# Delta-rule values convolved by token through HBM, and inverse factors turned on VectorE before their store

## What was changed

The values no longer take `convturn`, `convtap` and the turns of `dv`. They stay with tokens on partitions: `vout` stores a group's values in HBM behind three rows of zeros, `vshift` reads them back shifted by one, two and three tokens, `vrows` broadcasts the taps' rows to all partitions, and `vtap` multiplies and adds on VectorE. The multiplication by beta is then one pass in place. The factors `ck` are transposed in blocks of 32x32 by VectorE and stored in runs of 32 numbers by four transfers instead of number by number in one. In the tail, the first three quarters' sums are added ahead, and two of every four stores are issued by ScalarE.

```diff
+    def token_conv(g, slot):
+        s = END[f"dz{g}"] + 1
+        put(slot, "kept", f"dv{g}")
+        put(slot + 1, "vout", g)
+        put(s - 5, "vrows", g, 1)
+        put(s - 3, "vshift", g, 1)
+        put(s - 2, "vtap", g, 0)
+        put(s - 0, "vtap", g, 1)
+        put(s + 10, "vrows", g, 0)
+        put(s + 12, "vshift", g, 2)
+        put(s + 15, "vtap", g, 2)
+        put(s + 16, "vshift", g, 3)
+        put(s + 19, "vtap", g, 3)
+        put(s + 21, "convsilu", f"dv{g}")
...
-        for key in (f"dk{g}", f"dq{g}", f"dv{g}"):
+        for key in (f"dk{g}", f"dq{g}"):
             if key != "dk0":
                 kept_conv(key, END[key])
+        token_conv(g, END[f"dv{g}"])
...
-        put(s + 36, "dv", g, 0), put(s + 36, "dv", g, 1)
+        put(s + 36, "dv", g)
...
         def cout(g):
             w.wait_ge(*at("dve:dss:ck", g))
-            e.dma_start(c_dram[g].rearrange("n p -> p n"), stat(NT * HB, "ck", g),
-                        allow_slow_non_contiguous=True).then_inc(sem("dma:cout"), 16)
+            for b in range(NSUB):
+                e.dma_start(c_dram[g][:, b * SUB:(b + 1) * SUB], stat(SUB, "turned ck", g)[b * SUB:b * SUB + NT * HB, :]
+                            ).then_inc(sem("dma:cout"), 16)
...
-            for n, scaled in ((0, "act:tail:b0"), (3, "dve:tail:b3"), (2, "dve:tail"), (1, "act:tail")):
+            for n, scaled in ((3, "dve:tail:b3"), (2, "dve:tail")):
...
-        def dv(g, i):
-            w.wait_ge(*at("dve:convsilu", f"dv{g}"))
-            p, y = open_bank("dv", g, i), blk("y", f"dv{g}")
-            for h in range(HB):
-                m = turn(p[:, h * P:(h + 1) * P], y[:, h * T + i * P:h * T + (i + 1) * P])
-            m.then_inc(sem("pe:dv"))
...
+        def vrows(g, z):
+            c = 2 * DN_W + g * NC
+            load(claim("taps", g, z).rearrange("p (j n) -> p j n", j=2),
+                 a["dn_conv_w"][0, 2 * z:2 * z + 2, c:c + NC].unsqueeze(0).broadcast_to([P, 2, NC]), f"dma:vrows{z}")
+
+        def vout(g):
+            w.wait_ge(*at("act:kept", f"dv{g}"))
+            w.wait_ge(*at("dve:kept", f"dv{g}"))
+            load(s_dram[g, CONV - 1:CONV - 1 + T, :].rearrange("(t p) n -> p t n", p=P),
+                 by_tile(blk("raw", f"dv{g}")), "dma:vout")
+
+        def vshift(g, j):
+            w.wait_ge(*at("dma:vout", g))
+            w.wait_ge(sem("dma:zero_rows"), 16)
+            load(by_tile(claim("shifted", g, j)),
+                 s_dram[g, CONV - 1 - j:CONV - 1 - j + T, :].rearrange("(t p) n -> p t n", p=P), f"dma:vshift{j}")
...
+            for n, scaled in ((0, "act:tail:b0"), (1, "act:tail")):
+                w.wait_ge(*at(scaled, i))
+                load(out[0, i * P:(i + 1) * P, n * NC:(n + 1) * NC], part(blk("x2", n), i), "dma:store")
...
+        def vtap(g, z):
+            y = claim("y", f"dv{g}") if z == 0 else blk("y", f"dv{g}")
+            if z == 0:
+                w.wait_ge(*at("dma:vrows1", g))
+                w.wait_ge(*at("act:kept", f"dv{g}"))
+                w.wait_ge(*at("dve:kept", f"dv{g}"))
+                tt(by_tile(y), by_tile(blk("raw", f"dv{g}")), over(tap_row(g, 0), 1, NT), ALU.mult).then_inc(sem("dve:vtap"))
+            else:
+                S = by_tile(blk("shifted", g, z))
+                w.wait_ge(*at("dve:vtap", g, z - 1))
+                w.wait_ge(*at(f"dma:vrows{1 if z == 1 else 0}", g))
+                w.wait_ge(*at(f"dma:vshift{z}", g))
+                after(tt(S, S, over(tap_row(g, z), 1, NT), ALU.mult))
+                tt(y, y, blk("shifted", g, z), ALU.add).then_inc(sem("dve:vtap"))
...
             after(tt(ck, rk, beta, ALU.mult))
-            ts(nck, ck, -1.0, ALU.mult).then_inc(sem("dve:dss:ck"))
+            ts(nck, ck, -1.0, ALU.mult)
+            e.transpose(stat(SUB, "turned ck", g), stat(SUB, "ck", g)).then_inc(sem("dve:dss:ck"))
...
-        def dv(g, i):
-            bv, hb = claim("bv", g), stat(NT * HB, "hb", g)
-            w.wait_ge(*at("pe:dv", g, i))
-            tt(heads(bv, i), by_head(bank("dv", g, i)), over(hb[:, i * HB:(i + 1) * HB], 2, P), ALU.mult
-               ).then_inc(sem("dve:dv"))
+        def dv(g):
+            y, hb = units(blk("y", f"dv{g}")), stat(NT * HB, "hb", g)
+            w.wait_ge(*at("dve:convsilu", f"dv{g}"))
+            w.wait_ge(*at("dve:dss:ck", g))
+            tt(y, y, over(hb, 2, P), ALU.mult).then_inc(sem("dve:dv"))
...
         def tail(i):
...
             if i == 0:
+                w.wait_ge(*at("act:sqsum", "r4", 2))
+                after(e.tensor_reduce(rest, acc("r4")[:, :, 0:3], AX, ALU.add))
+                ts(rest, rest, 1.0 / D, ALU.mult, EPS, ALU.add)
...
-            after(e.tensor_reduce(total[:, i:i + 1], acc("r4")[:, i, :], AX, ALU.add))
-            ts(total[:, i:i + 1], total[:, i:i + 1], 1.0 / D, ALU.mult, EPS, ALU.add).then_inc(sem("dve:tail"))
+            stt(total[:, i:i + 1], acc("r4")[:, i, 3:4], 1.0 / D, rest[:, i:i + 1], ALU.mult, ALU.add).then_inc(sem("dve:tail"))
```

More of the change, by code:

```diff
@@ L379 @@
     "scalars": ("gate0", "gate1", "gate2", "fsum", "rel0", "rel1"),
-    "conv": ("convturn", "convtap", "convsilu"),
+    "conv": ("convturn", "convtap", "convsilu"), "vconv": ("vrows", "vout", "vshift", "vtap"),
     "delta": ("dnorm", "dss", "drhs", "ddecay", "dmask", "dsc", "dinv", "dT", "dX", "dY", "dv", "du0",
@@ L401 @@
 for _engine, _names in {
-        "pe": "cols0 cols xturn gate1 fsum rel1 convturn dnorm dsc dX dv du0 dbu du1 do dout chan mdec mscore "
+        "pe": "cols0 cols xturn gate1 fsum rel1 convturn dnorm dsc dX du0 dbu du1 do dout chan mdec mscore "
               "mturn mnum mout ggate2 gsum gscore gkend gstate go gout alog aturn apv fturn",
@@ L405 @@
                "ggabs ggexp ggln gkend gsq gout aexp aturn apv fturn",
-        "dve": "cols xturn kept silu gate0 gate2 fsum rel0 rel1 convtap convsilu dsc dT dX dv dbu do "
+        "dve": "cols xturn kept silu gate0 gate2 fsum rel0 rel1 vtap convtap convsilu dsc dT dX dv dbu do "
                "dgate mdec mm mden mgate mgated yb yhalf ya yres x1w gload ggate0 ggate2 ggate3 gscore ggated anorm res2 res4 fact "
@@ L449, in block_table @@
             n = number_of(key) if key not in ("gq", "gk") else 0
-            last = {"dk": ("pe:convturn", key, 2), "dq": ("pe:convturn", key, 2), "dv": ("pe:convturn", key, 2),
+            last = {"dk": ("pe:convturn", key, 2), "dq": ("pe:convturn", key, 2),
                     "mv": ("pe:mnum", n), "gv": ("pe:go", n), "av": ("pe:apv", n, 3)}
-            live(("raw", key), ("kept", key), last.get(kind, ("pe:chan", key, 2)))
+            if kind == "dv":
+                live(("raw", key), ("kept", key), ("dve:vtap", n, 0), ("dma:vout", n))
+                live(("y", key), ("vtap", n, 0), ("pe:du1", n))
+                for z in range(1, CONV):
+                    live(("shifted", n, z), ("vshift", n, z), ("dve:vtap", n, z), home=NBLK + 7)
+                for z in range(2):
+                    live(("taps", n, z), ("vrows", n, z), ("dve:vtap", n, 1 if z else 3), home=NBLK + 3)
+            else:
+                live(("raw", key), ("kept", key), last.get(kind, ("pe:chan", key, 2)))
+        if kind in ("dk", "dq"):
+            live(("y", key), ("convtap", key, 0), ("pe:dsc", n, 5))
         if kind in ("dk", "dq", "dv"):
-            live(("y", key), ("convtap", key, 0), ("pe:dv", n, 1) if kind == "dv" else ("pe:dsc", n, 5))
             live(("th", key), ("convsilu", key), ("dve:convsilu", key))
@@ L477, in block_table @@
         live(("X", g), ("dinv", g), ("pe:dY", g, 128))
-        live(("bv", g), ("dv", g, 0), ("pe:du1", g))
         live(("u", g), ("du0", g), ("pe:do", g, 1))
@@ L525, in bank_table @@
     same = {"cols0": "dve", "cols": "dve", "fsum": "dve", "rel1": "dve", "dnorm": "act", "dsc": "dve",
-            "dX": "dve", "dv": "dve", "du0": "act", "dbu": "dve", "du1": "act", "do": "dve", "dout": "act",
+            "dX": "dve", "du0": "act", "dbu": "dve", "du1": "act", "do": "dve", "dout": "act",
             "chan": "act", "mdec": "dve", "mturn": "act", "mout": "act", "gscore": "dve",
@@ L586, in settle @@
         free = [h for h in range(homes) if h not in kept and (h not in now or done(now[h]) < start)]
-        if row[3] is not None:
+        if row[3] is not None and row[3] >= homes:
+            h = row[3]
+            assert h not in now or done(now[h]) < start, ("taken", row[0], now[h])
+        elif row[3] is not None:
             assert row[3] in free, ("taken", row[0], now[row[3]])
@@ L625, in _build @@
     gt = sb("gate_work", [P, 10, 2, 48])
-    sm = sb("stats", [P, 900])
+    sm = sb("stats", [P, 1120])
     gb = sb("gate_bias", [P, 48])
@@ L637, in _build @@
     t_dram = nc.dram_tensor("delta_inverses", (4, 2 * HB * NSUB, SUB, SUB), F32, kind="Internal").ap()
+    s_dram = nc.dram_tensor("before_convolution", (4, CONV - 1 + T, NC), F32, kind="Internal").ap()
     line_dram = nc.dram_tensor("rel_line", (AT_H, 2 * T), F32, kind="Internal").ap()
@@ L669, in at @@
```

(59 more changed lines are left out.)

## The program it belongs to

```python
def _causal_conv_silu(x, w):
    kw = w.shape[0]
    s = x.shape[1]
    xp = jnp.pad(x, ((0, 0), (kw - 1, 0), (0, 0)))
    y = sum(w[j].astype(jnp.float32) * xp[:, j:j + s] for j in range(kw))
    return jax.nn.silu(y)

# in _hybrid_layer
    qkv = _causal_conv_silu(dn_qkv, dn_conv_w)
    dq, dk_, dv_ = jnp.split(qkv, 3, axis=-1)
    dq = _l2norm(_heads(dq, DN_HEADS))
    dk_ = _l2norm(_heads(dk_, DN_HEADS))
    dv_ = _heads(dv_, DN_HEADS)
    beta = jax.nn.sigmoid(dn_b).transpose(0, 2, 1)
    ...
    h_b = _gated_delta_chunkwise(dq, dk_, dv_, beta, g)
```

## Where the time went without the edit

| | |
|---|---|
| median of three runs | 2355.34 us (2354.68 to 2355.84) |
| profiled execution, its own time | 2355.34 us |
| its span | 2353.5 us |
| TensorE busy | 2342.0 us, 100% |
| VectorE busy | 1430.4 us, 61% |
| ScalarE busy | 1180.2 us, 50% |
| GpSimd busy | 260.2 us, 11% |
| moved by DMA | 430.80 MB, 183 GB/s |

### Its profile

How to read it: one execution, slowest core, us unless ns; L and a number is a source line. 1 busy time by engine, 2 the same in 40 slices (tenths; PEclk the granted TensorE clock), 3 DMA queues, 4 the chain that set the end, 5 groups by cost and what they waited for, 6 DMA issues and landing times.

```text
span 2353.5 us, 28332 instructions
## 1 busy us (share of the span) xinstructions
PE 2342.0 (100%) x11368; PEld 1928.9 (82%) x11368; DVE 1430.4 (61%) x1708; ACT 1180.2 (50%) x1688; POOL 260.2 (11%) x344
## 2 busy tenths in 40 slices
PE   9999999999999999999999999999999999999998
PEld 7888888888888888888888778788888888888887
DVE  6655665675566555665865556576555455457775
ACT  6544454554445444555645455565444444445664
POOL 0063005306300530000000010000000000000000
PEclk9999999999999999999999999999999999999999
DMA  6565457546545754765675554466656655655554
GB/s 218 192 182 170 145 185 185 174 144 178 169 147 182 184 180 161 233 201 193 214 238 162 164 170 144 143 212 217 195 181 191 192 188 184 193 195 190 191 192 143
DMA packets 241425, 430.80 MB, mean 183 GB/s; under 512 B 32276, under 2 KB 36637, under 8 KB 241294
## 3 DMA queue, kind: packets, MB, share of 16 engines
q1 hardware_dynamic: 228240, 413.45, 54.9%
q10 hardware_dynamic: 13054, 15.54, 2.2%
HBM read 423.66 MB, written 5.29 MB: 182 GB/s over the span
## 4 chain that ended last, share of the span: by engine, by line
PE 99%; ACT 0%; issue 0%; DVE 0%; ACTq 0%; POOLq 0%; POOL 0%; DVEq 0%
PE gemm L1352 30%; PE gemm L1354 30%; PE gemm L1353 30%; PE side L944 3%; PE side L1042 1%; PE side L1275 0%; PE side L1290 0%; PE side L1314 0%; PE side L1101 0%; PE side L1046 0%; PE side L1244 0%; PE side L1158 0%; PE side L1149 0%; PE side L1087 0%; PE side L1067 0%
## 5 line engine op out<-in xcount | busy, mean ns | idle before, releaser
L1779 DVE TENSOR_TENSOR weight_lo<-weight_raw,weight_hi 128x1024 fp32r<-128x1024 f32 x776 | 963.5, 1245 | 732.8 <-ACT weight_hi L1380 730.6
L1380 ACT ACTIVATE weight_hi<-weight_raw 128x1024 fp32r<-128x1024 f32 x780 | 821.4, 1056 | 846.9 <-PE gemm L1354 819.7
L1352 PE MATMUL gemm<-weight_hi,x_hi 128*128 128x512 f32 x2368 | 937.7, 396 | 0.0
L1354 PE MATMUL gemm<-weight_hi,x_lo 128*128 128x512 f32 x2368 | 922.8, 390 | 0.0
L1353 PE MATMUL gemm<-weight_lo,x_hi 128*128 128x512 f32 x2368 | 922.0, 389 | 0.0
L1352 PEld LDWEIGHTS gemm<-weight_hi,x_hi 128*128 128x128 f32 x2368 | 444.7, 188 | 97.2 <-issue 7.9
L1354 PEld LDWEIGHTS gemm<-weight_hi,x_lo 128*128 128x128 f32 x2368 | 444.4, 188 | 94.2
L1353 PEld LDWEIGHTS gemm<-weight_lo,x_hi 128*128 128x128 f32 x2368 | 445.0, 188 | 88.8 <-issue 0.5
L1352 PE MATMUL gemm<-weight_hi,lhs_hi 128*128 128x512 f32 x736 | 287.1, 390 | 0.0
L1354 PE MATMUL gemm<-weight_hi,lhs_lo 128*128 128x512 f32 x736 | 286.4, 389 | 0.0
L1353 PE MATMUL gemm<-weight_lo,lhs_hi 128*128 128x512 f32 x736 | 286.3, 389 | 0.0
(11 more groups left out here) (200 smaller groups left out, 1017.4 us busy)
## 6 DMA issues: line engine op xcount, KB each, us to landing
weight_raw<-in_w_in_dram SPq DMA_DIRECT2D x206, 1024.0 KB, 5.1
weight_raw<-in_w_out_dram SPq DMA_DIRECT2D x48, 1024.0 KB, 5.1
weight_raw<-in_w_gate_dram SPq DMA_DIRECT2D x44, 1024.0 KB, 5.2
weight_raw<-in_w_up_dram SPq DMA_DIRECT2D x44, 1024.0 KB, 5.2
weight_raw<-in_w_down_dram SPq DMA_DIRECT2D x44, 1024.0 KB, 5.0
arena<-rel_line ACTq DMA_DIRECT2D x8, 384.0 KB, 6.3
weight_raw<-in_w_in_dram SPq DMA_DIRECT2D x4, 512.0 KB, 6.8
arena<-delta_blocks ACTq DMA_DIRECT2D x16, 128.0 KB, 5.3
```

The costliest lines, as they stand in the source:

```text
L1352: e.matmul(pair[i][:, :], xh[:, s], wh, start=first, stop=False)
L1354: m = e.matmul(pair[i][:, :], xl[:, s], wh, start=False, stop=last)
L1380: return e.activation(o, i, ACT.Copy, scale=scale)
L1779: return e.tensor_tensor(o, x, y, op)
```

## A guess before measuring

The prediction took TensorE to bound the kernel, busy 100% of the span: 2355.3 - 7.0 (turns) - 0.3 (tail) = 2348.0 us. It gave 8 times in 10 between 2346.3 and 2351.5 us, and 0.85 for faster by over 0.2%.

## Measured

Slower: a run takes 1.1% more time than it did.

The kernel after takes 2381.32 us (median of four runs, 2380.65 to 2384.58) beside 2355.41 us before: a ratio of 1.0113, 95% interval 1.010 to 1.0126. It is slower by 26 us.

What follows compares the result with a forecast made beforehand.

Steps and rivals of the forecast that it cites:

- TensorE bounds the kernel and work taken off it counts in full: Whole span: TensorE busy 100%; 64 turns fewer in `convturn` and `dv` were to save 7.0 us.
- a pair of passes, 2.4 us, fits into the lead of three slots: VectorE's weight splits: made three slots ahead, about 2.7 us a slot, they were to leave room for 2.4 us of passes.
- VectorE's passes cost their own time and nothing on GpSimd: VectorE, 61% busy: eight passes of 1.22 us a group, less work dropped, were to add 2.8 us a group.
- a late shifted copy could cost 12 us and give 2360 us: Opposite case: `vtap` holds up weight splits, three waits a group outlasting the lead by 1 us each; slower by over 0.2%: 0.06.
- the factors' new writing costs nothing: Factors' stores: coarser ones were to free DMA time for which TensorE was not waiting; no cost was counted.
- The tail, 0.3 us by estimate: Behind the last matmul: reduction and scaling become one operation, two engines issue the last stores; 0.3 us saved, an estimate.

## Review

### Why the forecast of 2348 us was wrong

**The main cause of the 26 us.** The values' convolution became passes of 1.2 us over 128x1024 on VectorE with both inputs in SBUF, and two of the places where they were put had no room. VectorE must split each half of the weights before TensorE can use it (a slot is one such half). One pair of passes stood in front of the scale factors' chain, after which the next weight half had come only 0.3 us before TensorE needed it: four waits of 3.0 us. Of each, 2.4 us go when the pair is moved and 0.6 us stay, which is what the transposition of the factors makes alone. The others ran during GpSimd's substitution and made it 4.0 to 5.1 us longer, 35.8 to 38.8 us having become 39.8 to 43.4. A load on ScalarE's queue in the even groups and a step queued on GpSimd in the odd ones wait for its end: TensorE waited 5.3, 4.5, 1.6 and 1.6 us. Behind five of these waits TensorE ran at half clock for 3.4 us, another 8.2 us. Together 33 us, against 7.5 us gained.

With the passes moved to other slots, together with their loads and the SiLU, and nothing of the change taken back, the kernel took 2354.1 us instead of 2381.3. With the first two taps alone moved it took 2368.8 us (one run) and the waits of 3.0 us fell to 0.6 to 0.7 us; with the others alone moved it took 2370.9 us (one run), the substitution fell to 35.5 and 35.2 us in the even groups, and the waits of 5.3 and 4.5 us to 0.4 and 0.2 us. So the placement is shown as the cause. That the odd groups' waits of 1.6 us come from the substitution is read from the trace alone: in all these kernels it stayed at 42.6 us or more there, and the waits at 0.9 us or more. Even with all passes moved the gain of 7.5 us did not show, as 6.9 us of short waits remain, 3.1 us of them where the transposition stands.

**That TensorE bounds the kernel and work taken off it counts in full: held.** The eight places where turns went are 0.85 to 1.25 us shorter each, 7.5 us in all, where 7.0 us were forecast.

**That a pair of passes, 2.4 us, fits into the lead of three slots: the step that failed.** It took the lead as whole everywhere, since TensorE did not wait before. A wait of zero doesn't say how much is left. Four slots behind a group's last projection it was 0.3 us, and VectorE's timeline before the change showed it: a wait of 2.95 us for GpSimd and four slow operations on eight columns, with no split between 119.1 and 125.1 us. The busy share of 61% that the forecast leaned on averages this away.

**That VectorE's passes cost their own time and nothing on GpSimd: failed too.** The forecast had 2.8 us more a group, 11 us in all; VectorE's busy time rose by 22.8 us, and by 14.7 us with the passes moved. Part of it is time in which its own operations were held up by GpSimd: three passes took 3.4 us instead of 1.2. That GpSimd, busy for 11% of the span, holds up others through its result while it inverts was not considered. The kernel before showed it already: the substitution's short operations took 1.1 to 1.4 us instead of 0.3 when a split had started ahead of them.

**That a late shifted copy could cost 12 us and give 2360 us: right in the link, wrong in the cause.** Passes did hold up the splits, but none for a landing: VectorE idled 0.4 us in all before the 35 passes of this form. The half clock, a quarter of what was lost, was in no term.

**That the factors' new writing costs nothing: missed by a small size.** Alone on the kernel before it took 2358.4 us beside 2355.9, an interval that just includes no change, but with four new waits of 0.6 to 0.7 us in the trace: a transposition of 0.2 us made the split lose a race with a GpSimd operation that it had won by 0.02 us. The times alone do not show it; the waits do.

**The tail, 0.3 us by estimate: open.** From the last matmul's start to the end it was 8.8 us before and 8.2 us after. But with the same tail and the passes moved it was 8.8 us again, so the 0.6 us are not shown to come from the change.

### What to carry to other kernels

Where the bounding engine never waits, read the slack before adding work to its suppliers: for the place in question, the time at which a weight half is ready against the time at which it is used, not the busy share. When work goes to VectorE with both inputs in SBUF, look for what GpSimd does beside it, and whether someone waits for the end of that. A saving of 7.5 us can be there in full and be lost four times over to placement; comparing the shift of the bounding engine's stream slot by slot shows gain and loss apart.

### What the runs showed of the hardware

- A GpSimd operation of about 50 columns took 0.3 us alone and 1.2 to 1.3 us beside a VectorE pass over 128x1024 with two SBUF inputs. It goes both ways, and who starts first wins: a weight split took 1.21 us when it started 0.02 us ahead of a GpSimd operation, and 2.01 us when it started 0.11 us behind one.
- Waits of TensorE of 2.8 to 2.9 us were followed by a stretch of 3.4 us at half clock in three of four cases in the kernel after, and in four of four in the one whose last taps alone were moved. The stretch began between 0.1 us before and 1.2 us after work had started again. Waits of up to 1.4 us had none in any run. Waits of 4.2 to 5.0 us were followed by 3.4 us of half clock in the kernel after, and by 6.8 us, beginning 1 to 2 us before work resumed, in the one whose first taps alone were moved; why the two differ is open. The Trainium skill, "TensorE: Matmul & The Clock Gate", Terms, counts the cost of such a stretch as half its length; 1.5 to 1.7 us for 3.4 us agree. The 2.3 and 2.5 us for 6.8 us are less, as part of these stretches lay in the wait.
